# The triangular inverses of a chunked DeltaNet: their 16x16 diagonal blocks on VectorE, three doubling levels left on TensorE

## The chip, the cores and the metric

The kernel runs on one core of a Trainium2 chip. The metric is the device time of one execution in microseconds. Three executions of the kernel before took 828.59, 829.09 and 829.90 us, median 829.09 us.

## The reference

One layer of a streaming encoder over 512 tokens of width 1024, float32: a combined projection; branch A, sliding-window attention; branch B, a gated DeltaNet with 4 heads of dimension 128; a gated merge; cross-attention into 256 memory tokens; a mixture of 32 experts (two per token); three RMSNorms between them. The change is in branch B, whose core is, for each head and each chunk of tokens:

```python
kk  = einsum('bhnld,bhnmd->bhnlm', kc, kc)
lhs = eye(CHUNK) + bc[..., :, None] * kk * decay_strict       # unit lower triangular
rhs = concatenate([bc[..., None] * vc, (bc * gamma)[..., None] * kc], axis=-1)
sol = triangular_solve(lhs, rhs, left_side=True, lower=True, unit_diagonal=True)
u0, w = sol[..., :B_VAL_DIM], sol[..., B_VAL_DIM:]
aqk = einsum('bhnld,bhnmd->bhnlm', qc, kc) * decay_incl
# then a scan over chunks: u = u0 - w @ state; o = ...; state = ...
```

The reference's chunk is 64 tokens. The kernel uses chunks of 128, of which there are four, and forms the inverse of each `lhs` itself.

## The kernel before

The program is one list of jobs (`job_order()`). TensorE runs the jobs strictly in that order; VectorE (DVE), ScalarE (ACT) and GpSimd (POOL) walk the same list, and each does its own part of the jobs that concern it, in the same order. Every job writes one of the eight PSUM banks and has one engine that empties it: `emptied_by(job)` says which, and `ON_ACT` lists the kinds that ACT empties. `bank_index` gives a job the bank that was used longest ago among those not kept back, and TensorE, before a job, waits until the job that held the bank before it (`before_in_bank`) has been emptied (L1397). Each engine sets a step semaphore after an operation and waits for it before its own next one.

Branch B works on pairs of chunks, (0, 1) and then (2, 3), each with four heads of 128x128 (`chunk_pair`). The jobs of a pair are, for chunk a and chunk b in turn:

- `G`: the decay differences. DVE subtracts (L1954), ACT takes the exponential (L1649), POOL masks (L925 strict, L927 inclusive).
- `kk`, `qk`: key-key and query-key products, scaled and masked by DVE into `x` and `aqk` (L1961).
- `tA`: transposes of `x`; DVE makes `a` (L1967). `tk`, `tv`: transposes of k and v, scaled by DVE (L1973, L1974, L1977). `tAT`: transposes of `a`, copied by ACT; POOL then makes the start values `x` and `xt`, which are the inverse of the 2x2 diagonal blocks (L931, L933).
- Doubling levels with block widths 2, 4, 8, 16, 32 and 64: `P` is a product that DVE masks (L1985), `PX` one that DVE subtracts from `xt` (L1991), after which DVE turns `xt` into `x` in 32x32 squares (L1993). Each job waits for the one before it of its own chunk.
- `w`, `u`, `o1`, `S`, `o2`: the scan over the two chunks.

Between these jobs stand 64 pieces of an unrelated projection, gate A: three matmuls of 512 columns each (L1074 to L1076), eight pieces for each of eight outputs. They fill TensorE while it would wait for the chain. `pieces_after(job)` says how many follow a job. All of them use bank 7, and ACT takes a tanh after every eighth (L1630). The weights of the pieces come in chunks through a ring of three; a chunk is split into a high part (ACT, L1516) and a low part (POOL, four operations, L869) ahead of its use, at jobs named in the table `said`.

After branch B come attention, the merge and the cross-attention, all bound to TensorE, and then the experts, whose weights (3 MB each) stream from HBM. The first experts' weights are issued by SP behind jobs of the cross-attention (`cq`, `ck`, `xs`, `xv`, `co`).

Of the kernel before, what the change touches and what calls it, by code (L numbers as in the profile page):

```python
# [33 lines left out]
P = 128  # L34
# [21 lines left out]
RT_SLOT = KD * 36 + 36  # L56
LEVELS = [1, 2, 4, 8, 16, 32, 64]
BANKS = 8
# [14 lines left out]

K_ID, K_INCL, K_STRICT, K_ONES, K_M1T, K_LEVEL = 0, 1, 2, 3, 4, 5
K_COLS = (K_LEVEL + len(LEVELS)) * P
K_IOTA = K_COLS
K_GIOTA = K_IOTA + EXPERTS
# [4 lines left out]
K_HALF = K_DEST + 2 * NT  # L82
K_ALL = K_HALF + 1


def constants():
# [7 lines left out]
    for n, b in enumerate(LEVELS):  # L94
# [3 lines left out]
        if b == 1:  # L98
            c[:, K_M1T * P:(K_M1T + 1) * P] = -m.T - np.eye(P)
            c[:, K_LEVEL * P:(K_LEVEL + 1) * P] = -m - np.eye(P)  # L100
# [93 lines left out]
SOFTMAX_AT = {("gb", 1): 0, ("sc", 2, 0): 1, ("sc", 3, 0): 2, ("gb", 5): 3}  # L194
ON_ACT = {"o2", "tAT", "w", "u", "ty", "ga", "gb", "pt", "pv", "aq", "ak", "av", "cq", "xs", "xp"}

# [57 lines left out]
def program(nc, x, mem, rel_bias_table, norm_mix_g, w_in, a_sink, b_conv_w, b_A_log, b_dt_bias, b_norm_g,  # L254
# [53 lines left out]
    for n, job in enumerate(jobs):  # L308
        gates, routes = at["G", 0] <= n <= at["ga", 7], n >= at["ra", LAST_TILE]
        if job[0] in ("gp", "ga"):  # L310
            bank_index[job] = BANKS - 1
        elif job[0] == "wo":
# [3 lines left out]
        elif job == ("rt", LAST_TILE):  # L316
            bank_index[job] = bank_index["ra", LAST_TILE]
        elif job[0] in LATE_BANKS:
            bank_index[job] = LATE_BANKS[job[0]] + (job[1] if job[0] == "kr" else 0)
        else:  # L320
            kept = unfinished | ({BANKS - 1} if gates else set()) | ({0, 6, 7} if routes else set())
            bank_index[job] = min((b for b in range(BANKS) if b not in kept), key=lambda b: at[held[b]] if b in held else -1)
# [12 lines left out]
    with ExitStack() as ctx:  # L335
# [15 lines left out]
        ring = sb("ring", [P, RING, CHUNK_W])  # L351
        cst = sb("cst", [P, K_SLOT])
        ids = sb("ids", [P, 2 * NT], I32)
# [119 lines left out]
        idx = [cut(1).bitcast(I32) for _ in range(UNROLL)]  # L473
        cut = cutter(cst, K_COLS, K_M1T * P)
        at_slot = [cut(NT * CAP, "p (t s) -> p t s", t=NT) for _ in range(2)]
        own_slot = spare_row.rearrange("p (t h s) -> p t h s", t=NT, h=2)
        own_token = cst[:, K_M1T * P:K_M1T * P + NT * P].rearrange("p (t l) -> p t l", t=NT)
        y_weight = spare_row.rearrange("p (j t l) -> p j t l", j=2, t=2)
        own_gain = [cut(NT), cut(NT)]
        dest_of = [cut(NT * EXPERTS, "p (t e) -> p t e", t=NT) for _ in range(2)]  # L480
        junk_e = cut(EXPERTS)
# [50 lines left out]
        a_ready = sem("a_ready")  # L532
        x0_ready = sem("x0_ready")
        aqk_ready, kside_ready, v_ready = sem("aqk_ready"), sem("kside_ready"), sem("v_ready")
# [132 lines left out]
        def everywhere(v, n):  # L667
# [8 lines left out]
        small = [  # L676
            (cst[:, P:], consts[:, P:K_SLOT]), (rt[:, RT_SLOT:RT_SLOT + CAP + 2 * NT + 1], consts[:, K_SLOT:K_ALL]), (table[0:BUCKETS, :], rel_bias_table),
            (sink, everywhere(a_sink, A_HEADS)), (a_log, everywhere(b_A_log, B_HEADS)),
# [176 lines left out]
        def _(pool):  # L855
# [37 lines left out]
            for job in jobs:  # L893
# [26 lines left out]
                if k == "G":  # L920
# [5 lines left out]
                    for own in range(2) if b else ():  # L926
                        after(pool.tensor_tensor(work["e"][:, own], work["e"][:, own], over_heads(const(K_INCL)), ALU.mult), dec_ready)  # L927
                if k == "tAT":
                    b = c % 2
                    pool.wait_ge(a_ready, c + 1)  # L930
                    after(pool.tensor_tensor(work["x"][:, b], work["a"][:, b], over_heads(const(K_LEVEL)), ALU.mult))  # L931
                    job_empty(pool, job)
                    after(pool.tensor_tensor(work["xt"][:, b], work["at"][:, b], over_heads(const(K_M1T)), ALU.mult), x0_ready)  # L933
                if k == "xs":
# [126 lines left out]
        def _(pe):  # L1061
# [31 lines left out]
            def emit(job):  # L1093
# [135 lines left out]
                if k in ("G", "kk", "qk", "tA", "tk", "tAT", "tv", "w", "u", "o1", "o2", "S", "ty", "P", "PX"):  # L1229
# [11 lines left out]
                    if k == "w":  # L1241
                        job_empty(pe, ("PX", c, len(LEVELS) - 1))
                    if k == "P" and job[2] == 1:
                        pe.wait_ge(x0_ready, c + 1)
                    if k == "P" and job[2] > 1:
                        job_empty(pe, ("PX", c, job[2] - 1))
# [265 lines left out]
        def _(act):  # L1512
            after, _, _, _ = steps(act, step["act"])

# [49 lines left out]
            for n, job in enumerate(jobs):  # L1564
# [206 lines left out]
        def _(dve):  # L1771
# [54 lines left out]
            def choose_experts(c):  # L1826
# [7 lines left out]
                after(ts(oh[1][:, c, :], iota, sel_e[:, c, 1:2], None, ALU.is_equal), oh_ready)  # L1834

            for job in jobs:
                k, o, c = job[0], bank_of(job), job[-1]
# [119 lines left out]
                if k in ("kk", "qk"):  # L1957
                    b, dst, dec = c % 2, *(("x", "a") if k == "kk" else ("aqk", "e"))
                    dve.wait_ge(dec_ready, 4 * (c // 2) + b + (1 if k == "kk" else 3))
                    for h in range(B_HEADS):  # L1960
                        ins = stt(out=work[dst][:, b, h], in0=oh4[:, h], scalar=rk16[:, 4 * c + h:4 * c + h + 1], in1=work[dec][:, b, h], op0=ALU.mult, op1=ALU.mult)  # L1961
                        mark(ins) if h < 3 else after(ins, ap_ready if k == "kk" else aqk_ready)
                    tell(e)
                if k == "tA":

                    for h in range(B_HEADS):
                        ins = stt(out=work["a"][:, c % 2, h], in0=oh4[:, h], scalar=s_bk[:, 4 * c + h:4 * c + h + 1], in1=ident, op0=ALU.mult, op1=ALU.subtract)  # L1967
                        mark(ins) if h < 3 else after(ins, a_ready)
                    tell(e)
                if k == "tk":  # L1970
                    if c == 0:
                        dve.wait_ge(zero_out, 16)
                    after(tt(work["bgk"][:, c % 2], oh4, per_head(s_bgk, c), ALU.mult))  # L1973
                    after(tt(work["kd"][:, c % 2], oh4, per_head(s_kd, c), ALU.mult), kside_ready)  # L1974
                    tell(e)
                if k == "tv":
                    after(tt(work["bv"][:, c % 2], oh4, per_head(s_bv, c), ALU.mult), v_ready)  # L1977
                    tell(e)
# [239 lines left out]
```

## Time and profile before

| | us |
|---|---|
| three executions, median (lowest to highest) | 829.09 (828.59 to 829.90) |
| span of the profiled execution, first to last instruction | 827.4 |
| median less that span | 1.7 |
| TensorE busy | 775.1 (94%) |
| DVE / ACT / POOL busy | 343.8 / 239.2 / 312.3 |
| branch B's two pairs of chunks | 153.6 to 286 |

The profiled execution gives its span alone; its own time is taken to be the span and the 1.7 us beside it. Busy TensorE time counts matmuls as they overlap in the pipeline. Times in the rows count from the start of the span.

### The profile page before, as it was taken

The numbers are of one execution on the slowest core, as the hardware profiler recorded it, in microseconds if no ns is written. First come the engines' busy times: TensorE is split into PE (matmuls) and PEld (weight loads), VectorE is DVE, ScalarE is ACT, GpSimd is POOL, SyncE is SP. The second block draws the span as 40 slices with busy tenths as digits, with TensorE's granted clock in tenths as the row PEclk, the third lists the DMA queues.
The fourth block names the chain that finished last, engine by engine and source line by source line (L and its number), as shares of the span: only waits on it lengthen the run. The fifth ranks groups of instructions, "written<-read, shape, count | busy, mean of one in ns | idle before, by whom it ended". The sixth has DMA issues, their size and how long they took to land.

```text
span 827.4 us, 14485 instructions
## 1 busy us (share of the span) xinstructions
PE 775.1 (94%) x5739; PEld 623.0 (75%) x5739; DVE 343.8 (42%) x767; ACT 239.2 (29%) x417; POOL 312.3 (38%) x354
## 2 busy tenths in 40 slices
PE   5999999999999999999999999998999999988785
PEld 5987788888988877788888887866777777756651
DVE  6466651474575484325512624372222221121126
ACT  5344242112221458632222445331111111110012
POOL 3774434542242244143542454334333333322111
PEclk9999999999999999999999999999999999999998
DMA  9956832402202232446478255679999999999976
GB/s 250 167 108 119 266 66 55 98 2 52 51 1 53 51 102 52 94 102 187 81 157 229 70 173 183 254 282 343 388 388 388 390 387 383 392 386 381 390 299 250
DMA packets 74347, 166.95 MB, mean 202 GB/s; under 512 B 18838, under 2 KB 46310, under 8 KB 66344
## 3 DMA queue, kind: packets, MB, share of 16 engines
q1 hardware_dynamic: 65856, 150.66, 57.7%
q0 software_dynamic: 5392, 9.61, 3.5%
q10 hardware_dynamic: 3032, 5.74, 2.2%
q8 instruction: 47, 0.77, 0.4%
q14 instruction: 20, 0.16, 0.1%
HBM read 157.31 MB, written 16.97 MB: 211 GB/s over the span
## 4 chain that ended last, share of the span: by engine, by line
PE 64%; DMA 25%; DVE 4%; POOL 2%; issue 2%; ACT 2%; SPq 1%; DVEq 0%; POOLq 0%; ACTq 0%
DMA arena<-in_w_exp_up 23%; PE bank L1067 15%; PE bank L1074 13%; PE bank L1076 13%; PE bank L1075 13%; PE bank L1424 2%; DMA arena<-y_half 1%; PE bank L1434 1%; PE bank L1115 1%; PE bank L1225 1%; PE bank L1167 1%; POOL w_low L889 1%; PE bank L1279 1%; POOL xres L927 1%; PE bank L1411 1%
## 5 line engine op out<-in xcount | busy, mean ns | idle before, releaser
L869 POOL TENSOR_TENSOR ring_low<-ring,w_high 128x512 fp32r<-128x512 f32 (+1 forms) x64 | 83.6, 1306 | 124.7 <-ACT w_high L1516 120.7
L1074 PE MATMUL bank<-h_hi,w_high 128*128 128x512 f32 x296 | 122.1, 412 | 0.9 <-ACT arena L1630 0.9
L1075 PE MATMUL bank<-h_lo,w_high 128*128 128x512 f32 x296 | 115.8, 391 | 0.0
L1424 PEld LDWEIGHTS bank<-arena,hT 128*64 128x64 f32 x1728 | 96.6, 136 | 24.1 <-issue 12.5
L1424 PE MATMUL bank<-arena,hT 128*64 128x128 f32 x1728 | 100.7, 274 | 8.2 <-DMA arena<-in_w_exp_up 6.1
L869 POOL TENSOR_TENSOR w_low<-ring,w_high 128x512 fp32r<-128x512 f32 x56 | 75.1, 1341 | 59.9 <-ACT w_high L1516 55.8
L2142 DVE SCALAR_TENSOR_TENSOR rt<-rt,bank 128x128 f32<-128x128 f32 x32 | 9.2, 288 | 175.2 <-ACT rt L1733 175.2
L1516 ACT ACTIVATE w_high<-ring 128x2048 fp32r<-128x2048 f32 (+1 forms) x32 | 58.9, 1839 | 57.1 <-PE bank L1076 37.2
L1074 PEld LDWEIGHTS bank<-h_hi,w_high 128*128 128x128 f32 x296 | 55.7, 188 | 15.2 <-issue 3.5
L1076 PE MATMUL bank<-h_hi,ring_low 128*128 128x512 f32 x168 | 66.1, 393 | 0.0
L1075 PEld LDWEIGHTS bank<-h_lo,w_high 128*128 128x128 f32 x296 | 55.7, 188 | 9.5
L1434 PE MATMUL bank<-arena,rt 128*64 128x512 f32 x216 | 52.3, 605 | 10.3 <-DVE rt L2146 10.3
L990 POOL DMA_INDIRECT y_half<-rows,cst x31 | 31.7, 1021 | 74.0 <-ACT rows L1737 73.2
L1074 PE MATMUL bank<-w_high,h_hi 128*128 128x512 f32 (+1 forms) x144 | 52.6, 365 | 0.5 <-DVE h_lo L2041 0.5
L1076 PE MATMUL bank<-w_high,h_lo 128*128 128x512 f32 (+1 forms) x144 | 51.2, 356 | 0.0
L1737 ACT ACTIVATE rows<-bank 128x512 f32<-128x512 f32 x32 | 19.1, 598 | 108.6 <-PE bank L1434 108.6
L1076 PE MATMUL bank<-h_hi,w_low 128*128 128x512 f32 x128 | 49.9, 390 | 0.0
L1075 PE MATMUL bank<-w_low,h_hi 128*128 128x512 f32 (+1 forms) x128 | 44.8, 350 | 0.0
L1733 ACT ACTIVATE rt<-bank 128x128 f32<-128x128 f32 x32 | 8.9, 278 | 108.2 <-PE bank L1424 105.3
L985 POOL DMA_INDIRECT hT<-h_rows,rt x31 | 30.5, 982 | 24.5 <-POOL rt L980 23.7
L1076 PEld LDWEIGHTS bank<-h_hi,ring_low 128*128 128x128 f32 x168 | 31.5, 188 | 7.4
L1516 ACT ACTIVATE arena<-bank 128x512 f32<-128x512 f32 (+1 forms) x39 | 23.3, 597 | 46.4 <-PE bank L1076 26.1
(325 smaller groups left out, 1368.7 us busy)
## 6 DMA issues: line engine op xcount, KB each, us to landing
arena<-in_w_exp_gate SPq DMA_DIRECT2D x27, 1024.0 KB
arena<-in_w_exp_up SPq DMA_DIRECT2D x27, 1024.0 KB
arena<-in_w_exp_down SPq DMA_DIRECT2D x27, 1024.0 KB
ring<-in_w_in SPq DMA_DIRECT2D x33, 512.0 KB, 6.7
ring<-in_w_exp_gate SPq DMA_DIRECT2D x5, 1024.0 KB
ring<-in_w_exp_up SPq DMA_DIRECT2D x5, 1024.0 KB
ring<-in_w_exp_down SPq DMA_DIRECT2D x5, 1024.0 KB
xres<-in_x SPq DMA_DIRECT2D x8, 512.0 KB, 7.3
```

The source lines that it names most:

```text
L869: after(pool.tensor_tensor(low, full, high, ALU.subtract), w_lo if kk == KD - 2 else step["pool"])
L985: pool.indirect_dma_start(out=xg[:, b % DEEP, :], out_offset=None, in_=h_rows, in_offset=bass.IndirectOffsetOnAxis(ap=idx[b][0:CAP, :], ax ...
L990: pool.indirect_dma_start(out=y_half, out_offset=bass.IndirectOffsetOnAxis(ap=at_y, axis=0), in_=ysb[:, y, :], in_offset=None, bounds_chec ...
L1067: ins = pe.matmul(o, l, r, start=(n == 0), stop=(n == len(pairs) - 1))
L1074: pe.matmul(o, l_hi, r_hi, start=(n == 0), stop=False)
L1075: pe.matmul(o, l_hi, r_lo, start=False, stop=False)
L1076: ins = pe.matmul(o, l_lo, r_hi, start=False, stop=(n == count - 1))
L1424: ins = pe.matmul(bank[CAP * half:CAP * half + CAP, 1, P * n:P * n + P], xgT[:, x, kk, :], w[:, kk, P * half:P * half + P], start=(kk == 0 ...
L1434: ins = pe.matmul(bank[CAP * half:CAP * half + CAP, o, :], hidT[:, CAP * kk:CAP * kk + CAP], down[:, kk, 512 * half:512 * half + 512], sta ...
L1516: after(nc.scalar.activation(o, i, ACT.Copy, scale=scale), s)
L1737: nc.scalar.activation(ysb[:, y, :], bank[:, 4 + b % 2, :], ACT.Copy).then_inc(y_sb, 1)
L2142: nc.vector.scalar_tensor_tensor(out=gated, in0=gate_th, scalar=1.0, in1=bank[:, 1, 0:P], op0=ALU.add, op1=ALU.mult).then_inc(step["dve"], 1)
```

## The change

The 16x16 diagonal blocks of all eight systems of a pair (2 chunks, 4 heads; 8 blocks each, so 64 blocks, each worked in two halves of columns) are inverted by DVE in one routine, `invert_blocks`. ACT first copies the 32x32 diagonal squares out of `a`; DVE turns them, runs 15 steps of forward substitution on tiles of 8n elements per partition (n = 15 down to 1), turns the result back and spreads it into `x` and `xt`. TensorE keeps the levels 16, 32 and 64. The level jobs 2, 4 and 8 go, and so do POOL's two start operations. `tA` moves ahead of `qk`. `tk` and `tv` are now emptied by ACT, head by head. Pieces: eleven after `tv` of the second chunk of a pair, one after `tA` of the first. The pieces alternate between banks 7 and 6, and both are kept back from the other jobs.

```diff
-LEVELS = [1, 2, 4, 8, 16, 32, 64]
+LEVELS = [16, 32, 64]
+BLOCK = 16
...
 def pieces_after(job):
-    if k in ("tA", "tk", "tAT", "tv"):
+    if k == "tv" and job[1] % 2:
+        return 11
+    if k == "tA" and not job[1] % 2:
         return 1
     if k in ("P", "PX") and job[1] % 2:
-        return 1 if job[2] < 5 else 2
-    if job == ("qk", 3):
-        return 1
+        return 1 if job[2] < 1 else 2
     return 2 if k in ("u", "S") or job == ("w", 1) else 0
...
-        for kind in ("G", "kk", "qk", "tA", "tk", "tAT", "tv"):
+        for kind in ("G", "kk", "tA", "qk", "tk", "tAT", "tv"):
             out += [(kind, a), (kind, b)]
-        for n in range(1, len(LEVELS)):
+        for n in range(len(LEVELS)):
...
-ON_ACT = {"o2", "tAT", "w", ...
+ON_ACT = {"o2", "tAT", "tk", "tv", "w", ...
...
-    for n, job in enumerate((("P", 0, 1), ("PX", 0, 5), ("P", 2, 1), ("PX", 2, 5))):
+    for n, job in enumerate((("kk", 0), ("PX", 0, 1), ("kk", 2), ("PX", 2, 1))):
         said["w_in", C_GA + 256 * (n + 1)] = job
...
         if job[0] in ("gp", "ga"):
-            bank_index[job] = BANKS - 1
+            bank_index[job] = BANKS - 1 - job[1] % 2
...
-            kept = unfinished | ({BANKS - 1} if gates else set()) | ...
+            kept = unfinished | ({BANKS - 2, BANKS - 1} if gates else set()) | ...
...
@@ POOL: the start values go
-                if k == "tAT":
-                    ...
-                    after(pool.tensor_tensor(work["x"][:, b], work["a"][:, b], over_heads(const(K_LEVEL)), ALU.mult))
-                    ...
-                    after(pool.tensor_tensor(work["xt"][:, b], work["at"][:, b], over_heads(const(K_M1T)), ALU.mult), x0_ready)
@@ TensorE
+                    if k == "P" and job[2] == 0:
+                        job_empty(pe, ("tAT", c))
                         pe.wait_ge(x0_ready, c + 1)
@@ ACT
+                if k == "tA":
+                    act.wait_ge(a_ready, c + 1)
+                    ...
+                    for lo in range(0, P, TURN):
+                        own = slice(lo, lo + TURN)
+                        copy(by_column[own], work["a"][own, b, :, own], diagonal_ready if lo == P - TURN else step["act"])
+                if k == "tk":
+                    ...
+                    for name, s in (("bgk", s_bgk), ("kd", s_kd)):
+                        for h in range(B_HEADS):
+                            copy(work[name][:, c % 2, h], oh4[:, h], ..., scale=s[:, n:n + 1])
+                    tell(e)
@@ DVE
+            def invert_blocks(pair):
+                after(nc.vector.tensor_copy(solved..., const(K_SEED)))
+                dve.wait_ge(diagonal_ready, 2 * pair + 2)
+                four_times = diagonal.rearrange(...).to_broadcast([P, 2 * BLOCK, 4, 2 * B_HEADS])
+                after(nc.vector.transpose(turned_rows[:, 0:4 * 256], four_times))
+                for j in range(BLOCK - 1):
+                    n = BLOCK - 1 - j
+                    column = own_block[:, :, :, 33 * j + 1:33 * j + 1 + n].to_broadcast([P, 4, 2, n])
+                    below, under = product[:, :, :, j + 1:BLOCK], solved[:, :, :, j + 1:BLOCK]
+                    after(tt(below, column, solved[:, :, :, j:j + 1].to_broadcast([P, 4, 2, n]), ALU.mult))
+                    after(tt(under, under, below, ALU.subtract))
+                after(nc.vector.transpose(by_system, solved...))
+                for b in range(2):
+                    after(tt(blocks, per_chunk[:, b]..., own, ALU.mult), x0_ready)
+                for b in range(2):
+                    after(nc.vector.transpose(work["xt"][:, b]..., work["x"][:, b]...))
...
                 if k in ("kk", "qk"):
                     ...
                     tell(e)
+                    if k == "qk" and not b:
+                        invert_blocks(c // 2)
```

The rest of the diff moves tables and scratch tiles (`cst` grows, the level masks shrink to two, `at_slot`, `own_token` and `dest_of` get other addresses).

## Rows read from the trace of the kernel before

**Rows 1.** The page, part 1: busy time of each engine, its share, instructions.
```profile
PE 775.1 (94%) x5739; PEld 623.0 (75%) x5739; DVE 343.8 (42%) x767; ACT 239.2 (29%) x417; POOL 312.3 (38%) x354
```
**Rows 2.** Stretches: length; busy of PE, PEld, DVE, ACT, POOL; clock; DMA; GB/s.
```profile
153.60:169.50 15.90, 15.20 (x106) 12.88 (x105) 12.04 (x37) 3.06 (x5) 9.54 (x8) 1.00 0.32 67
...
286.00:340.00 54.00, 54.00 (x295) 41.23 (x294) 30.55 (x77) 38.71 (x98) 23.05 (x14) 1.00 0.34 79
600.00:820.00 220.00, 196.59 (x2178) 141.28 (x2174) 51.76 (x124) 28.73 (x63) 60.94 (x107) 1.00 0.97 371
```
**Rows 3.** Timeline (start, length, operation, count): TensorE, level 8 of pair 0.
```profile
179.84 2.27 PE L1067 MATMUL bank<-xres 128*128 128x128 f32 x16
...
182.41 0.40 PE L1076 MATMUL bank<-h_hi,ring_low 128*128 128x512 f32 x1
182.65 1.89 PE L1067 MATMUL bank<-hT,xres 128*128 128x64 f32 x16
...
185.13 1.07 PE L1067 MATMUL bank<-xres 128*128 128x128 f32 x8
```
**Rows 4.** The same timeline: G of pair 0; four transposes and the piece behind them.
```profile
153.61 1.95 PE L1067 MATMUL bank<-cst,tiny 128*128 128x128 f32 x16
...
163.05 0.60 PE L1279 MATMUL bank<-cst,arena 128*128 128x128 f32 x4
163.40 0.48 PE L1074 MATMUL bank<-h_hi,w_high 128*128 128x512 f32 x1
```
**Rows 5.** Timeline of DVE, the groups of pair 0 after G.
```profile
159.48 1.13 DVE L1961 SCALAR_TENSOR_TENSOR xres<-bank,tiny,arena 128x128 f32<-128x128 f32 x4 [0.21 <-POOL arena L925]
...
162.21 1.13 DVE L1961 SCALAR_TENSOR_TENSOR hT<-bank,tiny,xres 128x128 f32<-128x128 f32 x4 [0.24 <-POOL xres L927]
163.48 2.40 DVE L1967 SCALAR_TENSOR_TENSOR arena<-bank,tiny,cst 128x128 f32<-128x128 f32 x8
```
**Rows 6.** Groups of ACT by shape: count, busy, mean ns, idle before.
```profile
L1579 ACT ACTIVATE bank<-xres 128x128 f32<-128x128 f32 x8 | 2.3, 282 | 5.8 <-DVE xres L2006 5.6
```
**Rows 7.** Groups of DVE by shape.
```profile
L1985 DVE TENSOR_TENSOR xres<-bank,cst 128x512 f32<-128x512 f32 x20 | 13.8, 692 | 6.3 <-PE bank L1067 6.1
L1993 DVE STREAM_TRANSPOSE xres<-hT 128x512 f32<-128x512 f32 x16 | 11.4, 711 | 0.5
L1997 DVE STREAM_TRANSPOSE xres<-hT 32x128 f32<-32x128 f32 x8 | 2.4, 303 | 0.3
L1782 DVE TENSOR_TENSOR tiny<-tiny 128x32 f32<-128x32 f32 x3 | 0.6, 193 | 0.1
L1782 DVE TENSOR_TENSOR tiny<-tiny 128x16 f32<-128x16 f32 x3 | 0.5, 175 | 0.1
```
**Rows 8.** Timeline of DVE, small operations that follow one another.
```profile
122.83 0.19 DVE L1783 SCALAR_TENSOR_TENSOR tiny<-tiny 128x32 f32<-128x32 f32 x1
123.06 1.18 DVE L1784 SCALAR_TENSOR_TENSOR tiny<-tiny 128x32 f32<-128x32 f32 x1
```
**Rows 9.** Timeline of POOL, beside Rows 8 and in the pairs.
```profile
122.90 5.44 POOL L869 TENSOR_TENSOR ring_low<-ring,w_high 128x512 fp32r<-128x512 f32 x4 [2.15 <-ACT w_high L1516]
...
159.45 2.66 POOL L927 TENSOR_TENSOR xres<-xres,cst 128x512 f32<-128x512 f32 x2
```
**Rows 10.** Stretches of a microsecond in which TensorE's granted clock was low.
```profile
21.00:22.00 1.00, 0.74 (x6) 0.57 (x5) 0.96 (x2) 0.08 (x1) 0.92 (x2) 0.88 1.30 239
...
23.00:24.00 1.00, 1.00 (x6) 1.00 (x6) 0.97 (x2) 0.91 (x2) 0.92 (x2) 0.50 1.03 421
...
25.00:26.00 1.00, 1.00 (x10) 1.00 (x10) 0.97 (x1) 1.00 (x1) 1.00 (x1) 0.91 1.39 135
```
**Rows 11.** Timelines of pair 2: G, DVE on kk of chunk 3, P of width 16.
```profile
217.45 1.95 PE L1067 MATMUL bank<-cst,tiny 128*128 128x128 f32 x16
...
223.69 1.13 DVE L1961 SCALAR_TENSOR_TENSOR xres<-bank,tiny,arena 128x128 f32<-128x128 f32 x4 [0.23 <-PE bank L1076]
...
249.67 1.60 PE L1067 MATMUL bank<-xres 128*128 128x128 f32 x10
```

More of the change, by code:

```diff
@@ L72 @@
 C_AQ, C_AK, C_BQ, C_BZ, C_AB, C_GA, C_GB = 0, 512, 768, 2304, 2816, 2824, 3848
-K_ID, K_INCL, K_STRICT, K_ONES, K_M1T, K_LEVEL = 0, 1, 2, 3, 4, 5
-K_COLS = (K_LEVEL + len(LEVELS)) * P
-K_IOTA = K_COLS
+K_ID, K_INCL, K_STRICT, K_ONES, K_SEED, K_LEVEL = 0, 1, 2, 3, 4, 5
+K_COLS = (K_LEVEL + 2) * P
+K_BLOCK = K_COLS
+K_IOTA = K_BLOCK + P // BLOCK
 K_GIOTA = K_IOTA + EXPERTS
@@ L83 @@
 K_ALL = K_HALF + 1
+CST_WORDS = K_SLOT + 2 * NT * CAP + 88
 def constants():
@@ L93, in constants @@
     c[:, K_ONES * P:(K_ONES + 1) * P] = 1.0
-    for n, b in enumerate(LEVELS):
+    for n, b in enumerate(LEVELS[:2]):
         blk = i // b
@@ L97, in constants @@
         c[:, (K_LEVEL + n) * P:(K_LEVEL + n + 1) * P] = m
-        if b == 1:
-            c[:, K_M1T * P:(K_M1T + 1) * P] = -m.T - np.eye(P)
-            c[:, K_LEVEL * P:(K_LEVEL + 1) * P] = -m - np.eye(P)
+    column_of, row_of = 4 * (i[:, None] % 32 // 8) + i[None, :] // 32, i[None, :] % BLOCK
+    c[:, K_SEED * P:(K_SEED + 1) * P] = column_of == row_of
+    c[:, K_BLOCK:K_BLOCK + P // BLOCK] = i[:, None] // BLOCK == np.arange(P // BLOCK)
     c[:, K_IOTA:K_IOTA + EXPERTS] = np.arange(EXPERTS)
@@ L194 @@
 SOFTMAX_AT = {("gb", 1): 0, ("sc", 2, 0): 1, ("sc", 3, 0): 2, ("gb", 5): 3}
-ON_ACT = {"o2", "tAT", "w", "u", "ty", "ga", "gb", "pt", "pv", "aq", "ak", "av", "cq", "xs", "xp"}
+ON_ACT = {"o2", "tAT", "tk", "tv", "w", "u", "ty", "ga", "gb", "pt", "pv", "aq", "ak", "av", "cq", "xs", "xp"}
 COPIED_BY_DVE = (("xp", 2, 0), ("xp", 3, 0))
@@ L320, in program @@
         else:
-            kept = unfinished | ({BANKS - 1} if gates else set()) | ({0, 6, 7} if routes else set())
+            kept = unfinished | ({BANKS - 2, BANKS - 1} if gates else set()) | ({0, 6, 7} if routes else set())
             bank_index[job] = min((b for b in range(BANKS) if b not in kept), key=lambda b: at[held[b]] if b in held else -1)
@@ L351, in program @@
         ring = sb("ring", [P, RING, CHUNK_W])
-        cst = sb("cst", [P, K_SLOT])
+        cst = sb("cst", [P, CST_WORDS])
         ids = sb("ids", [P, 2 * NT], I32)
@@ L405, in program @@
         work["p"] = work["e"]
+        cut = cutter(rows[:, :, :].rearrange("p t d -> p (t d)"), 2 * D, A_HEADS * A_KEYS)
+        diagonal, inverse, solved = cut(2 * TURN * B_HEADS), cut(P), cut(P, "p (k u r) -> p k u r", k=4, u=2)
+        product = inverse.rearrange("p (k u r) -> p k u r", k=4, u=2)
+        turned_rows = hT[:, :, :].rearrange("p k t -> p (k t)")[:, 0:2 * (32 * BLOCK + BLOCK)]
         o_sb += [work["bgk"][:, b] for b in range(2)]
@@ L473, in program @@
         idx = [cut(1).bitcast(I32) for _ in range(UNROLL)]
-        cut = cutter(cst, K_COLS, K_M1T * P)
+        cut = cutter(cst, K_COLS, K_SEED * P)
+        dest_of = [cut(NT * EXPERTS, "p (t e) -> p t e", t=NT) for _ in range(2)]
+        cut = cutter(cst, CST_WORDS, K_SLOT)
+        own_token = cst[:, K_SLOT:K_SLOT + NT * P].rearrange("p (t l) -> p t l", t=NT)
         at_slot = [cut(NT * CAP, "p (t s) -> p t s", t=NT) for _ in range(2)]
         own_slot = spare_row.rearrange("p (t h s) -> p t h s", t=NT, h=2)
-        own_token = cst[:, K_M1T * P:K_M1T * P + NT * P].rearrange("p (t l) -> p t l", t=NT)
         y_weight = spare_row.rearrange("p (j t l) -> p j t l", j=2, t=2)
         own_gain = [cut(NT), cut(NT)]
-        dest_of = [cut(NT * EXPERTS, "p (t e) -> p t e", t=NT) for _ in range(2)]
         junk_e = cut(EXPERTS)
@@ L532, in program @@
         a_ready = sem("a_ready")
-        x0_ready = sem("x0_ready")
+        diagonal_ready, x0_ready = sem("diagonal_ready"), sem("x0_ready")
         aqk_ready, kside_ready, v_ready = sem("aqk_ready"), sem("kside_ready"), sem("v_ready")
@@ L676, in program @@
         small = [
-            (cst[:, P:], consts[:, P:K_SLOT]), (rt[:, RT_SLOT:RT_SLOT + CAP + 2 * NT + 1], consts[:, K_SLOT:K_ALL]), (table[0:BUCKETS, :], rel_bias_table),
+            (cst[:, P:K_SLOT], consts[:, P:K_SLOT]), (rt[:, RT_SLOT:RT_SLOT + CAP + 2 * NT + 1], consts[:, K_SLOT:K_ALL]), (table[0:BUCKETS, :], rel_bias_table),
             (sink, everywhere(a_sink, A_HEADS)), (a_log, everywhere(b_A_log, B_HEADS)),
@@ L1242, in emit @@
                         job_empty(pe, ("PX", c, len(LEVELS) - 1))
-                    if k == "P" and job[2] == 1:
+                    if k == "P" and job[2] == 0:
+                        job_empty(pe, ("tAT", c))
                         pe.wait_ge(x0_ready, c + 1)
-                    if k == "P" and job[2] > 1:
+                    if k == "P" and job[2] > 0:
                         job_empty(pe, ("PX", c, job[2] - 1))
@@ L1512, in _ @@
         def _(act):
-            after, _, _, _ = steps(act, step["act"])
+            after, _, tell, _ = steps(act, step["act"])
             def copy(o, i, s, scale=1.0):
@@ L1649, in _ @@
                     after(nc.scalar.activation(work["e"][:, c % 2], work["e"][:, c % 2], ACT.Exp), dec_exp)
+                if k == "tA":
+                    act.wait_ge(a_ready, c + 1)
+                    b = c % 2
+                    by_column = diagonal.rearrange("p (m s) -> p s m", s=2 * B_HEADS)[:, B_HEADS * b:B_HEADS * b + B_HEADS]
+                    for lo in range(0, P, TURN):
+                        own = slice(lo, lo + TURN)
+                        copy(by_column[own], work["a"][own, b, :, own], diagonal_ready if lo == P - TURN else step["act"])
                 if k == "tAT":
                     copy(work["at"][:, c % 2], oh4, e)
+                if k == "tk":
+                    act.wait_ge(coef_ready, 1)
+                    if c == 0:
+                        act.wait_ge(zero_out, 16)
+                    for name, s in (("bgk", s_bgk), ("kd", s_kd)):
+                        for h in range(B_HEADS):
+                            n = 4 * c + h
+                            copy(work[name][:, c % 2, h], oh4[:, h], kside_ready if name == "kd" and h == 3 else step["act"], scale=s[:, n:n + 1])
+                    tell(e)
+                if k == "tv":
+                    for h in range(B_HEADS):
+                        n = 4 * c + h
+                        copy(work["bv"][:, c % 2, h], oh4[:, h], v_ready if h == 3 else step["act"], scale=s_bv[:, n:n + 1])
+                    tell(e)
                 if k == "w":
@@ L1834, in choose_experts @@
                 after(ts(oh[1][:, c, :], iota, sel_e[:, c, 1:2], None, ALU.is_equal), oh_ready)
+            def invert_blocks(pair):
+                after(nc.vector.tensor_copy(solved.rearrange("p k u r -> p (k u r)"), const(K_SEED)))
+                dve.wait_ge(diagonal_ready, 2 * pair + 2)
+                four_times = diagonal.rearrange("p (m o s) -> p m o s", o=1, s=2 * B_HEADS).to_broadcast([P, 2 * BLOCK, 4, 2 * B_HEADS])
+                after(nc.vector.transpose(turned_rows[:, 0:4 * 256], four_times))
+                own_block = turned_rows.rearrange("p (o u c) -> p o u c", o=1, u=2)
+                for j in range(BLOCK - 1):
[4 more added lines that the diff above has]
+                    after(tt(under, under, below, ALU.subtract))
+                by_system = inverse.rearrange("p (s q k) -> p k q s", s=2 * B_HEADS, q=4)
+                after(nc.vector.transpose(by_system, solved.rearrange("p k u r -> p (k u r)")))
+                per_chunk = inverse.rearrange("p (b h o m) -> p b h o m", b=2, h=B_HEADS, o=1)
+                own = cst[:, K_BLOCK:K_BLOCK + P // BLOCK].rearrange("p (o i n) -> p o i n", o=1, n=1).to_broadcast([P, B_HEADS, P // BLOCK, BLOCK])
+                for b in range(2):
+                    blocks = work["x"][:, b].rearrange("p h (i m) -> p h i m", m=BLOCK)
+                    after(tt(blocks, per_chunk[:, b].to_broadcast([P, B_HEADS, P // BLOCK, BLOCK]), own, ALU.mult), x0_ready)
+                for b in range(2):
+                    after(nc.vector.transpose(work["xt"][:, b].rearrange("p h l -> p (h l)"), work["x"][:, b].rearrange("p h l -> p (h l)")))
             for job in jobs:
@@ L1968, in _ @@
                         mark(ins) if h < 3 else after(ins, a_ready)
[L1969 to L1977, printed above, removed]
                     tell(e)
```

3 lines of the change are left out of this document (removed).

## The prediction

> **What bounds the kernel now.** I read four views in this order. The page first: TensorE is busy 94% of the span [rows 1]. Then stretches by stage: TensorE works 15.2 of the 15.9 us ahead of the first doubling level, all of the 54 us behind branch B, and is granted its full clock in both; in the expert stage the DMA share is 0.97 [rows 2]. So up to the experts a microsecond of TensorE's time, work or waiting, is a microsecond of the kernel. The experts' stage starts when the earlier jobs let it (SP issues its first weights behind jobs of the cross-attention), so a shift of the front moves it whole. Third, TensorE's timeline in a doubling level; fourth, DVE's between two jobs, because the change makes TensorE wait for DVE.
>
> **What goes.** One level of a pair takes 5.29 us, from P at 179.84 to the next P at 185.13, of which two pieces are some 1.4 [rows 3]. Three levels a pair go. I don't sum what is removed; I put the moment at which the P of width 16 starts against the new one, since from there on both kernels do the same jobs with the same pieces. Before, that is 185.13 in pair 0 [rows 3], 31.5 us behind the pair's G at 153.61 [rows 4].
>
> **The new front of a pair.** DVE ends `kk` of chunk 1 at 159.48 + 1.13. Its next groups start at 160.84, 162.21 and 163.48 [rows 5]; each is four operations of the same shape, so in the new order these places belong to `tA` of chunk 0, `tA` of chunk 1 and `qk` of chunk 0. So `a` of chunk 1 is there at 162.21 + 1.13 = 163.34, and `qk` of chunk 0 ends at 164.61. ACT's four copies of 128 elements cost 0.28 each [rows 6] and about 0.03 between, 1.25 in all, so with 0.17 for the release they end at 164.75 and DVE goes on at 164.9. The table copy ahead of it (0.2, nearest the 0.175 to 0.30 of rows 7) lies within that wait.
>
> `invert_blocks` then, one after another on DVE, because each operation waits for the last:
> - a transpose of 1024: 512 elements take 0.711, 128 take 0.303 [rows 7], so 1.06 ns an element, and 1.28 with the gap;
> - 30 small operations of 8n elements, n from 15 to 1, 1920 elements in all. 16 elements take 0.175 and 32 take 0.193, 512 take 0.692 [rows 7]: a fixed 0.16 and 1.04 ns an element. They follow one another at 0.23 for 32 elements [rows 8], so 0.035 lies between. 30 x 0.195 + 2.0 = 7.8;
> - the transpose back, 0.34; two products of 512 into `x`, 2 x 0.73; two transposes of 512 into `xt`, 2 x 0.745 [rows 7].
>
> Strides of 33 words and broadcasts are in no row; I take the rows' price and keep, as bounds, nothing more and twice the time of the 1920 elements (+2.0 a pair). A row's fixed price reaches down to 16 elements, so less than this I exclude.
>
> **The wait that this adds.** What is queued behind it on DVE is `qk` of chunk 1: `invert_blocks` is called in the branch of `qk` of chunk 0, and DVE takes jobs in order. So the bank of `qk` of chunk 1 is emptied only after the whole routine. Now the banks. With 6 and 7 kept back, the pair's jobs go round six banks. Counted from G: G, G, kk, kk, tA, tA, qk, qk, tk, tk, tAT, tAT, tv, tv. The fourteenth, `tv` of chunk 1, gets the bank of the eighth, `qk` of chunk 1. TensorE must wait for that bank, and the eleven pieces that could cover the inversion stand behind `tv` of chunk 1 in TensorE's order. They cover nothing. TensorE waits for the whole routine, then runs `tv`, then the pieces, then P. In the kernel before, seven banks were in the round and `qk` of chunk 1 was emptied at once, so this wait has no row; its length follows from the sum.
>
> Without POOL: 164.9 + 1.28 + 7.8 + 0.34 + 1.46 + 1.49 = 177.3, and `qk` of chunk 1 with its gaps 1.3: 178.6. POOL: its four subtractions for the weights (1.36 each, 5.4 in all) now stand at `kk` of chunk 0, behind the masks that end at 162.1 [rows 9], so at 162.1 to 167.5. The small operations start at 166.2. A small operation of DVE that met such a subtraction took 1.18 in place of 0.19 [rows 8, 9]. I charge the overlap, 1.3; bounds 0 and 5.4 (all four meet the routine, if the high part comes late). That gives 179.9, and `tv` of chunk 1 starts at 180.1. TensorE has run out of work at about 165.3, when `tv` of chunk 0 is through (its bank is that of `qk` of chunk 0, emptied at 164.6), so it stands still for 14.8 us.
>
> ACT is no bound: eight and four scaled copies per chunk for `tk` and `tv` are 24 x 0.31 = 7.4, with 1.3 for `tAT` 8.7 us from 164.8 on, over before 175. If the DVE wait were not there, ACT would be next but one, behind `x`.
>
> Behind the wait: `tv`, four transposes, 0.35 from their start to the next job's [rows 4]; eleven pieces of three matmuls, 0.23 to 0.24 apart [rows 3], 7.7. P at 188.15.
>
> **The clock.** The one long low stretch of the front begins while TensorE has gaps (0.74 us busy in the microsecond at 21) and adds up to 3.4 us at 0.50, with TensorE fully busy in it until it is granted its clock again at 25.9 [rows 10]. Nothing in the trace is idle for 14 us, so I expect that the clock is at 1.2 GHz when `tv` resumes, and stays for such a stretch: half the speed for 3.4 us is 1.7 us. Bounds 0 (it stays at 2.4 GHz) and 3.4. The Trainium skill (TensorE: Matmul & The Clock Gate, What's actually happening) speaks against a change that stops TensorE: the throttled state is the default and activity releases it. By that rule the two stretches of 1.7 us are paid; if a wait alone did not lower the clock, the sum would be 3.4 us less. The trace of before shows neither, since it has no such wait.
>
> **The sum.** Pair 0: P at 188.15 + 1.7 = 189.85 against 185.13, +4.7. Pair 2 starts at 217.45, and there DVE's kk of chunk 3 starts 6.24 behind G, not 5.87 [rows 11, 5, 4], so P comes at 217.45 + 36.24 + 0.37 = 254.06 against 249.67 [rows 11]: +4.4. Pieces: from each P of width 16 on both kernels run the same number, but the new kernel has run 12 in each pair ahead of it where the old had 14 and 15, and four are left over behind branch B (the old list had one place to spare). There TensorE is never idle [rows 2], so 4 x 0.70 = +2.8. Together +11.9. The profiled execution's span is 827.4, so 839.3, and with the 1.7 us beside a span 841.0, the same as 11.9 on the median of 829.1.
>
> What costs nothing: the smaller constants table (it lands long before its use; bounds 0 and half a microsecond gained), POOL's start products that go (their engine is not late), `high` and `low` parts at other jobs, as long as the chunk has landed: the ring's slot is free at `aq` 1, ahead of G.
>
> **Rivals.**
> - A, the other side: the cover works, because `tv` of chunk 1 does not wait for the bank of `qk` of chunk 1. Then TensorE runs `tv` and the pieces from 165.3 to 173.4 and stands until `x` of chunk 0 is ready: 164.9 + 1.28 + 7.8 + 1.3 + 0.34 + 0.73 + 0.17 = 176.5. DVE is busy with `xt` and `qk` until 179.9, which holds up the first mask by 1.8, so the level of width 16 runs as if begun at 178.3: -6.8, in pair 2 -7.2, with the pieces left over +2.8: -11.2, 817.9. It decides where the idle time before `tv` is under some 9 us. For it speaks that eleven pieces, 7.7 us, stand ahead of P and would fit into the wait; against it, the order of jobs on DVE and the round of six banks, which I followed job by job. 7%.
> - B, POOL's subtractions meet the small operations in full: 5.4 in place of 1.3 in each pair, +8.2, 849.2. It needs the high part (ACT, 1.9 us behind the exponentials) to come 4 us later than the 160 that I expect. The Trainium skill has a rule for this (SBUF — State Buffer, Who interferes with whom): a DVE instruction with two SBUF inputs contends with a GpSimd instruction that reads SBUF. The 1.18 us of rows 8 agrees; the transposes, with one input, would be spared by that rule. 9%.
> - C, no change: the expert stage takes up what the front loses. For it speaks a DMA share of 0.97 there [rows 2]; against, that its first weights are issued behind jobs of the front. 829. 3%.
>
> **Chances.** The forecast 81%, A 7%, B 9%, C 3%. Bounds around the forecast: clock -3.4 to +3.4, POOL -2.6 to +8.2, elements 0 to +4. Half of them together give 835 to 849, and B's edge is in it. I name 834 to 850; A and C lie outside. Under 0.2% (1.7 us) the measurement can't tell from no change. Faster 0.07, same 0.03, slower 0.90.
>
> **What would show it.** In the profile after: one idle stretch of TensorE in each pair, near 14.8 us, ended by DVE's `qk` of chunk 1 and directly ahead of the transposes of `tv`; eleven pieces behind it, the first ones at a clock of 0.50; 30 small operations in about 7.8 us, with one of them over a microsecond beside POOL's L869; the P of width 16 at 36 us behind G. Wrong: pieces that run while DVE substitutes (A); several long small operations (B); `tv` released by ACT; or an expert stage shorter than before by what the front lost (C).

## The result and the profile after

The changed kernel took 840.32 us in the median of four executions (839.46 to 842.26); the kernel before took 829.50 (828.59 to 829.99) beside it. The ratio is 1.0135, 95% interval [1.0123, 1.0147]: 1.35% slower, where 841.0 us was predicted.

The page's part 1 after, busy time by engine, answers to [rows 1]; the two lines below it are TensorE's busy tenths in 40 slices and its granted clock in the same slices.

```profile
PE 759.8 (90%) x5547; PEld 610.9 (73%) x5547; DVE 338.7 (40%) x793; ACT 263.7 (31%) x481; POOL 302.4 (36%) x346
...
PE   5999999849839999999999999997999999988785
...
PEclk9999999969969999999999999999999999999999
```

TensorE works 15 us less than before and is idle more. Two slices stand out, with a 4 and a 3 in them; in the same two slices the granted clock is down, to 6 tenths. These are the two pairs.

TensorE's timeline (start, length, line, operation, count, in brackets the idle time ahead and what ended it) in pair 0: G, the transposes of `tk` and `tAT` and of `tv` of the first chunk, and on to the P of width 16:

```profile
153.64 1.95 PE L1069 MATMUL bank<-cst,tiny 128*128 128x128 f32 x16
...
164.64 2.35 PE L1282 MATMUL bank<-cst,arena 128*128 128x128 f32 x20
179.88 1.12 PE L1282 MATMUL bank<-cst,arena 128*128 128x128 f32 x4 [12.89 <-DVEq L591]
180.65 0.78 PE L1076 MATMUL bank<-h_hi,w_high 128*128 128x512 f32 x1
181.22 0.63 PE L1077 MATMUL bank<-h_lo,w_high 128*128 128x512 f32 x1
181.65 0.63 PE L1078 MATMUL bank<-h_hi,ring_low 128*128 128x512 f32 x1
...
184.62 0.40 PE L1076 MATMUL bank<-h_hi,w_high 128*128 128x512 f32 x1
184.86 0.39 PE L1077 MATMUL bank<-h_lo,w_high 128*128 128x512 f32 x1
...
190.16 1.95 PE L1069 MATMUL bank<-xres 128*128 128x128 f32 x16
```

The reader is to see three things. Twenty transposes are done at once, five jobs of four; the sixth job, four transposes of `tv` of chunk 1, starts when TensorE has stood still for 12.89 us. The eleven pieces stand behind it. And their first matmuls follow one another at 0.43 us, the later ones at 0.23.

DVE in the same stretch; the small operations between the first two and the last two are left out:

```profile
163.65 1.13 DVE L2008 SCALAR_TENSOR_TENSOR hT<-bank,tiny,xres 128x128 f32<-128x128 f32 x4 [0.43 <-PE bank L1069]
164.92 0.23 DVE L1862 COPY rows<-cst 128x128 f32<-128x128 f32 x1
165.87 1.25 DVE L1865 STREAM_TRANSPOSE hT<-rows 128x1024 f32<-128x1024 f32 x1 [0.72 <-ACT rows L1519]
167.15 0.61 DVE L1871 TENSOR_TENSOR rows<-hT,rows 128x120 f32<-128x120 f32 x1
167.79 0.28 DVE L1872 TENSOR_TENSOR rows<-rows 128x120 f32<-128x120 f32 x1
...
174.85 0.17 DVE L1871 TENSOR_TENSOR rows<-hT,rows 128x8 f32<-128x8 f32 x1
175.06 0.17 DVE L1872 TENSOR_TENSOR rows<-rows 128x8 f32<-128x8 f32 x1
175.27 0.39 DVE L1874 STREAM_TRANSPOSE rows<-rows 128x128 f32<-128x128 f32 x1
175.69 1.42 DVE L1879 TENSOR_TENSOR xres<-rows,cst 128x512 f32<-128x512 f32 x2
177.15 1.46 DVE L1881 STREAM_TRANSPOSE hT<-xres 128x512 f32<-128x512 f32 x2
178.64 1.13 DVE L2008 SCALAR_TENSOR_TENSOR hT<-bank,tiny,xres 128x128 f32<-128x128 f32 x4
```

The last row is `qk` of chunk 1. It ends at 179.77, and TensorE's `tv` begins at 179.88. `x` had been ready since 177.11.

Stretches (length; busy of PE, PEld, DVE, ACT, POOL; clock; DMA share; GB/s) around it:

```profile
167.00:180.00 13.00, 0.12 (x1) 0.12 (x2) 11.53 (x40) 7.43 (x19) 0.62 (x1) 0.65 0.00 0
180.00:181.00 1.00, 1.00 (x5) 1.00 (x6) 0.00 (x0) 0.00 (x0) 0.00 (x0) 0.50 0.00 0
...
184.00:185.00 1.00, 1.00 (x4) 0.77 (x4) 0.00 (x0) 0.00 (x0) 0.00 (x0) 0.70 0.00 0
```

Pair 2, TensorE, answers to [rows 11]:

```profile
222.04 1.95 PE L1069 MATMUL bank<-cst,tiny 128*128 128x128 f32 x16
...
248.77 1.11 PE L1282 MATMUL bank<-cst,arena 128*128 128x128 f32 x4 [13.20 <-DVEq L591]
...
258.76 1.95 PE L1069 MATMUL bank<-xres 128*128 128x128 f32 x16
```

### The profile page after: what moved, and what is told of

Same layout as the page of the kernel before. It is cut to its first block, busy times and chain, and to the rows that moved or that the text cites. A ratio compares the mean times of both kernels' runs of the same rounds, so it can differ in the third digit from the quotient of the medians.

```text
span 840.5 us, 14135 instructions
## 1 busy us (share of the span) xinstructions
PE 759.8 (90%) x5547; PEld 610.9 (73%) x5547; DVE 338.7 (40%) x793; ACT 263.7 (31%) x481; POOL 302.4 (36%) x346
## 4 chain that ended last, share of the span: by engine, by line
PE 63%; DMA 23%; DVE 8%; ACT 2%; POOL 2%; issue 2%; SPq 0%; ACTq 0%; DVEq 0%; POOLq 0%
PE bank L1076 13%; PE bank L1078 13%; PE bank L1077 13%; DMA arena<-in_w_exp_up 13%; PE bank L1069 12%; DMA ring<-in_w_exp_up 8%; PE bank L1427 3%; PE bank L1437 2%; DMA hT<-h_rows,rt 1%; DMA h_rows<-rows 1%; DVE rows L1871 1%; PE bank L1510 1%; DVE rows L1872 1%; PE bank L1117 1%; PE bank L1227 1%
## 5 line engine op out<-in xcount | busy, mean ns | idle before, releaser
L1078 PE MATMUL bank<-h_hi,ring_low 128*128 128x512 f32 x168 | 67.8, 404 | 0.0
L1076 PEld LDWEIGHTS bank<-h_hi,w_high 128*128 128x128 f32 x296 | 56.7, 191 | 14.8 <-issue 3.5
L1437 PE MATMUL bank<-arena,rt 128*64 128x512 f32 x216 | 53.1, 613 | 10.4 <-DVE rt L2186 10.4
```

The lines of the kernel that those rows point to most:

```text
L1076: pe.matmul(o, l_hi, r_hi, start=(n == 0), stop=False)
L1078: ins = pe.matmul(o, l_lo, r_hi, start=False, stop=(n == count - 1))
L1437: ins = pe.matmul(bank[CAP * half:CAP * half + CAP, o, :], hidT[:, CAP * kk:CAP * kk + CAP], down[:, kk, 512 * half:512 * half + 512], sta ...
```

## The experiments

All are the changed kernel with the edit shown. The kernel before was timed beside them: 828.86 us beside the first four, 829.27 beside the last three, 829.50 beside the changed kernel. So a difference to the changed kernel's 840.32 holds to some 0.6 us. Theory W is the wait of TensorE for the bank of `qk` of the second chunk. Rival L says that the length of DVE's routine itself sets the time, and that the pieces would not fit beside it in whatever order.

**The routine called one job later.**

```diff
-                    if k == "qk" and not b:
+                    if k == "qk" and b:
                         invert_blocks(c // 2)
```

> The changed kernel with one word changed: the routine that inverts the blocks is called behind qk of the second chunk of a pair, not ahead of it. Theory W (TensorE loses its time to the bank of that qk, which tv of the second chunk must have): the bank is emptied at about 166, tv and its eleven pieces run beside the inversion and end by 175, and P of width 16 starts when x is ready, near 177.0 in pair 0 where the changed kernel has 190.16; its first mask is held up 0.8 us by the transposes of xt. That is -12.3 and -12.1 in the two pairs, about 816 us, and less than before the change. Rival L (the length of VectorE's chain itself sets the time, and the pieces would not fit beside it whatever the order): x comes a little later than now, nothing is gained, 839 to 842 us.

Measured: 816.58 us (814.51 to 818.47), ratio to the kernel before 0.9856 [0.9839, 0.9873]. TensorE in pair 0:

```profile
166.20 0.66 PE L1282 MATMUL bank<-cst,arena 128*128 128x128 f32 x4 [0.60 <-DVEq L591]
176.88 2.02 PE L1069 MATMUL bank<-xres 128*128 128x128 f32 x16 [2.41 <-DVE xres L1879]
179.82 1.97 PE L1069 MATMUL bank<-hT,xres 128*128 128x64 f32 x16 [0.22 <-DVE xres L2025]
```

`tv` waits 0.60 us, and P starts 13.3 us sooner than at 190.16. What it waits for now is `x` itself. L is refuted: the pieces run beside the inversion, and TensorE then stands for 2.4 us more. The whole loss of 1.35%, and a gain of 1.44% that it hid, turn on one job's place.

**The pieces ahead of the waiting job.**

```diff
-    if k == "tv" and job[1] % 2:
+    if k == "tv" and not job[1] % 2:
         return 11
```

> The changed kernel with the eleven pieces behind tv of the first chunk of a pair instead of the second. The order on VectorE and the wait for the bank stay. Theory W: the pieces run in the wait, up to about 174.7; TensorE still stands some 5 us until tv of the second chunk gets its bank at 179.9, and P starts at 180.3 instead of 190.16, up to 1.7 us later if the clock is low again there: -8.2 to -9.9 a pair, 820.5 to 824, I say 822 us. Rival L: 839 to 842 us.

Measured: 824.93 us (824.10 to 826.68), ratio 0.9953 [0.9939, 0.9968]. The wait is still there, shorter by what was put into it:

```profile
180.21 1.11 PE L1282 MATMUL bank<-cst,arena 128*128 128x128 f32 x4 [5.64 <-DVEq L591]
181.11 3.08 PE L1069 MATMUL bank<-xres 128*128 128x128 f32 x16
184.73 1.89 PE L1069 MATMUL bank<-hT,xres 128*128 128x64 f32 x16
```

Here the low clock falls on P itself, 3.08 us for 16 matmuls. From `tv` to the first PX it is 4.52 us, where `tv` (0.35) and the 2.48 us from P to PX of the changed kernel (190.16 to 192.64) make 2.83: the 1.7 us allowed for. In all 15.4 us less than the changed kernel, a little under W's 16.4 to 19.8, and so 0.9 us above the expected 824: the wait of pair 0 ended 0.3 us later than I put it, and the low clock cost all that was allowed for in pair 0 and 2.1 us in pair 2 (4.89 us from `tv` to the first PX).

**Seven banks, as before the change.**

```diff
-            bank_index[job] = BANKS - 1 - job[1] % 2
+            bank_index[job] = BANKS - 1
...
-            kept = unfinished | ({BANKS - 2, BANKS - 1} if gates else set()) | ...
+            kept = unfinished | ({BANKS - 1} if gates else set()) | ...
```

> The changed kernel with the bank rule of before: all pieces in bank 7, seven banks for the other jobs, so that tv of the second chunk takes the bank of qk of the first. Order and pieces as in the changed kernel. Theory W: no wait for qk of the second chunk; tv runs at 167, but the ninth piece needs the tanh of the first eight, which ACT takes only behind its copies for tk and tv, at about 177.5; pieces end at 180.4 and P starts there, not at 190.16: -9.7 a pair, 821 us, up to 824 if the clock falls in the wait of 5 us. Rival L: 839 to 842 us.

Measured: 825.86 us (824.41 to 826.44), ratio 0.9959 [0.9946, 0.9973]. The wait for `qk` is gone from the trace though DVE's order is untouched, and the one expected in its place is there, for ACT's tanh of the first eight pieces (L1633):

```profile
178.13 0.80 PE L1076 MATMUL bank<-h_hi,w_high 128*128 128x512 f32 x1 [5.76 <-ACT arena L1633]
182.50 1.95 PE L1069 MATMUL bank<-xres 128*128 128x128 f32 x16
```

So the bank is the link: with another bank for `tv`, the same order costs 14.5 us less. And with a single bank for the pieces another wait stands in the same place. The time is 1.9 us above the expected 824, because P came at 182.50 and not at 180.4. The wait ended at 178.1, not 177.5, and the four pieces behind it took 4.37 us, where 2.8 were expected: the granted clock was 0.50 until about 181.4.

**Half of the steps.** Seven of the fifteen steps of the substitution are left out, so the inverse is not the right one.

```diff
-                for j in range(BLOCK - 1):
+                for j in range(0, BLOCK - 1, 2):
```

> The changed kernel with every second step of the substitution left out (8 of 15 steps, 16 of 30 small operations), so the inverse is not the right one. The steps left out take 0.93 us for their elements and 14 x 0.195 us fixed, 3.7 us a pair. Theory W: TensorE waits for the end of VectorE's routine, so all of it comes back: 7.3 us less, 833 us. Rival L says the same; a rival that puts the loss on ACT's copies or on the clock alone says no more than 1 us less, 839 us or more. A pair's idle stretch would be 3.7 us shorter than the 12.9 and 13.2 us of the changed kernel.

Measured: 832.87 us (832.52 to 834.33), ratio 1.0048 [1.0035, 1.0062], 7.45 us less than the changed kernel, where 7.3 was expected. The idle stretch fell from 12.89 to 10.77, less than 3.7, because TensorE ran out of work earlier here, at 165.33 and not 166.99; `tv` started 3.8 us sooner. In pair 2 it fell from 13.20 to 9.70. Pair 0:

```profile
162.98 2.35 PE L1282 MATMUL bank<-cst,arena 128*128 128x128 f32 x20
176.09 1.12 PE L1282 MATMUL bank<-cst,arena 128*128 128x128 f32 x4 [10.77 <-DVEq L591]
```

Each microsecond of DVE's routine is one of the kernel, which a loss on ACT or on the clock would not give.

**TensorE kept busy in the wait.**

```diff
+                if job in (("tv", 1), ("tv", 3)):
+                    job_empty(pe, ("aq", 3) if job[1] == 1 else ("ga", 3))
+                    for _ in range(54):
+                        pe.matmul(bank[:, BANKS - 2, :], h_hi[:, 0, 0:P], h_hi[:, 0, :], start=True, stop=True)
                 if before_in_bank[job] and ...:
                     job_empty(pe, before_in_bank[job])
```

> The changed kernel with 54 matmuls of 512 columns that nobody reads, into the bank of the second output of gate A, put ahead of TensorE's wait for the bank of qk of the second chunk: 54 x 0.23 = 12.4 us of work inside the 12.9 to 13.2 us in which TensorE stands still. The wait ends where it did. If the low clock behind the wait costs its own time, tv and the eleven pieces take 8.05 us instead of 10.28 and 9.99, -2.2 and -1.9 us: 836.2 us. If the clock has no part in it, or matmuls run no slower at the lower one, 840.3 us stays. If the added matmuls outlast the wait, it is more than 840.3 us.

Measured: 836.63 us (835.68 to 836.90), ratio 1.0086 [1.0072, 1.0100]: 3.7 us less than the changed kernel, for 12 us of work added in each pair. The wait ends where it did, and what stands behind it is shorter:

```profile
180.01 0.66 PE L1282 MATMUL bank<-cst,arena 128*128 128x128 f32 x4 [0.97 <-DVEq L591]
188.12 1.95 PE L1069 MATMUL bank<-xres 128*128 128x128 f32 x16
```

8.11 us from `tv` to P, against 10.28 in the changed kernel. The stretches of this kernel:

```profile
167.00:180.00 13.00, 12.04 (x54) 9.60 (x52) 11.66 (x40) 7.43 (x19) 0.53 (x1) 1.00 0.00 0
180.00:185.00 5.00, 4.99 (x24) 4.19 (x25) 0.00 (x0) 1.47 (x4) 0.00 (x0) 1.00 0.01 2
```

The clock stays at 1.00, 2.4 GHz; in pair 2 it is 8.11 us too. So the low clock behind the waits cost 2.2 and 1.9 us in the traces and 3.7 us in the medians, a third of the loss of 10.8.

**Thirteen pieces.** The edit of e1_qk_first and:

```diff
     if k == "tv" and job[1] % 2:
-        return 11
+        return 13
```

> The kernel of e1_qk_first with thirteen pieces instead of eleven behind tv of the second chunk, so that none is left over behind branch B. In e1_qk_first TensorE still stands 2.41 us and 1.68 us ahead of P of width 16; two pieces take 1.4. If the wait for x has room for them, the four pieces left over (2.8 us) come back whole: 816.6 - 2.8 = 813.8 us. If the weights or the tanh of these pieces come too late there, nothing is gained: 816 to 818 us.

Measured: 812.04 us (811.53 to 813.55), ratio 0.9796 [0.9782, 0.9810]. TensorE's wait ahead of P shrank from 2.41 to 1.03 us, and the four pieces left over are gone. 4.5 us below e1_qk_first; 1.8 more than expected, which e1's own spread of 4 us covers. In the two profiled executions the attention's first scores of the second tile start 3.1 us sooner (271.11 against 274.20) and the span is 2.5 us shorter, near the expected 2.8.

**The mask earlier.** The edits of e6_thirteen_pieces, and the transpose into `xt` of the second chunk behind the first mask:

```diff
-                for b in range(2):
-                    after(nc.vector.transpose(work["xt"][:, b]..., work["x"][:, b]...))
+                turn_back(0)                     # turn_back(b) is the same transpose, of chunk b
...
                         after(tt(work["p"][:, b], oh4, over_heads(const(K_LEVEL + job[2])), ALU.mult), e)
+                        if job[2] == 0 and not b:
+                            turn_back(1)
```

> The kernel of e6_thirteen_pieces with the second transpose into xt moved behind the mask of the first P of width 16, so that VectorE masks 0.7 us earlier and the first PX starts 0.7 us earlier in each pair (in e1_qk_first PX waits 0.22 us for the mask, behind a P and piece that end at 179.6; so at most 0.9 can be had, and the piece behind P allows 0.2 of it). By the timeline 0.2 to 0.7 a pair: 812.4 to 813.4 us where e6_thirteen_pieces has 813.8 us. If the pieces already cover the mask, no difference.

Measured: 811.40 us (809.78 to 814.13), ratio 0.9786 [0.9765, 0.9807]. From P to the first PX it is 2.56 us (176.86 to 179.42) instead of 2.95 (176.70 to 179.65), 0.4 a pair, but the times of the two kernels overlap: no difference is shown. Both beat the kernel before by about 2%.

## Why the prediction was right

**The wait.** Its place, its cause and its order were as predicted: TensorE stops ahead of `tv` of chunk 1, DVE's `qk` of chunk 1 releases it, and the pieces stand behind. The start of `tv` was put at 180.1 and came at 179.88. That the bank is the cause is shown twice over: e1_qk_first moves its release, e3_seven_banks gives `tv` another bank, and each removes the wait. TensorE stood for 12.89 us and not for 14.8, because in this execution it ran out of work at 166.99 and not at 165.3: `qk` ran at a low clock (see the last section). That changes nothing in the time, since the end of the wait counts and not its start; in e4_half_the_steps, where `qk` ran at the full clock, the work ended at 165.33.

**Two terms were off, and one made up for the other.** The start of the inversion was put at 164.9 and came at 165.87. ACT's copies for `tA` took 0.44 us each and not 0.28; with gaps, eight of them hold ACT from 162.03 to 165.75. Their shape is 32x128, from SBUF to SBUF; the row I took [rows 6] is a copy of 128x128. Against that, POOL's subtractions cost 0.33 us in pair 0 (the first small operation took 0.61, the second, of the same size, 0.28) and not 1.3, since three of the four were over by then. That the two make up for each other is no mere luck: the small operation that met the last subtraction ended 0.15 us behind it (167.76 and 167.61), so a later start of the inversion left less to wait for. The prediction has the small operations free of POOL at 166.2 + 1.3 = 167.5; the trace has 167.15 + 0.33 = 167.5. In pair 2 it was the table copy that met the subtractions, 1.27 us for 0.23:

```profile
233.78 1.27 DVE L1862 COPY rows<-cst 128x128 f32<-128x128 f32 x1
235.09 1.25 DVE L1865 STREAM_TRANSPOSE hT<-rows 128x1024 f32<-128x1024 f32 x1
236.37 0.28 DVE L1871 TENSOR_TENSOR rows<-hT,rows 128x120 f32<-128x120 f32 x1
```

A copy has one input, yet it met POOL here: a subtraction had begun at 233.70, 0.08 us ahead of it. The Trainium skill (SBUF — State Buffer, Who interferes with whom) counts copies among the instructions that can enter a mode in which they take the port pair shared with GpSimd. The traces agree as far as they go: in the eight profiles with the routine this copy took 0.97 to 1.28 us in six pairs, each time begun early in a subtraction and ended about 0.1 us behind it, and 0.23 to 0.25 us in the other ten. In which mode it ran no trace shows. I had priced it as hidden. Most of it was: ACT's last copy ended at 234.51, and with the 0.12 us of pair 0 the transpose could have started at 234.63, so it cost some 0.5 us, an estimate from these rows.

**The small operations.** 30 of them took 8.08 us (167.15 to 175.23), 0.33 of that POOL's, so 7.75 where 7.8 was predicted; in pair 2, clear of POOL, they took 7.75 (236.37 to 244.12). The column stride of 33 words and the broadcasts cost nothing that shows in these times; the bound of +2.0 was not needed. The transpose of 1024 took 1.25, with the gap 1.28, as worked out.

**The clock.** 1.7 us a pair were predicted; `tv` and the pieces took 10.28 and 9.99 instead of 8.11, 2.2 and 1.9. The rate was right, half the clock and about half the speed (pieces' matmuls 0.43 apart, not 0.23); but the low stretch behind the wait lasted to 184.6, 4.7 us, in pair 2 4.1 us, instead of 3.4 [rows 10]. Behind the shorter waits of pair 0 of e2_pieces_before_tv_b, e3_seven_banks and e4_half_the_steps it lasted 3.3, 3.3 and 2.9 us. So one low stretch of the kernel before gave a fair size, and that it fits no better is chance. (The prediction also has the clock back at 25.9 there; by the mean of 0.91 in that microsecond it was back at 25.2. The 3.4 us stand.)

**The sum.** P of width 16 came at 190.16 and 258.76; predicted were 189.85 and, with the first pair's shift, 254.06 + 4.7 = 258.8. So the +9.1 of the two pairs is right, though terms of it cancel: the P of pair 0 came 0.3 us late, and from it to the G of pair 2 the changed kernel took 31.88 us, where the kernel before took 32.32. The four pieces left over were to cost 2.8, and only 1.97 is seen from the P of pair 2 to the attention's first scores of the second tile (after, then before; stretches as above):

```profile
258.76:299.60 40.84, 40.77 (x286) 35.39 (x284) 18.07 (x32) 11.69 (x27) 9.48 (x8) 1.00 0.25 52
249.67:288.54 38.87, 37.98 (x271) 32.80 (x270) 18.35 (x34) 10.10 (x29) 10.19 (x8) 1.00 0.25 53
```

The step that failed is "from each P of width 16 on both kernels run the same number", with nothing but the four pieces left over to pay for. Three things differ. TensorE runs fifteen matmuls more, which is five pieces: the place that the old list had to spare is filled now, and it cost 0.7 us. Against that, with one bank for all pieces the kernel before waited once for the tanh of the eight pieces before,

```profile
264.49 0.50 PE L1074 MATMUL bank<-h_hi,w_high 128*128 128x512 f32 x1 [0.75 <-ACT arena L1630]
```

and with two banks that wait is gone: between the same two jobs (the 64x64 products of the last level) lie 2.65 us and not 3.67. And the level of width 16 takes 2.48 us from P to PX and not 2.80, because `x` of both chunks is ready when it starts. I had not priced the second bank as a gain, nor the start of the level. With that, +11.1 reached the experts' stage in the profiled executions (first L1437 at 576.0, before L1434 at 564.9), and +10.8 the medians, where +11.9 was predicted; that the time itself is met within 0.7 us owes 0.4 to the kernel before, which took 829.50 beside the changed one and not 829.09. The experts' stage was not shorter than before, 264.5 us against 262.5 in the profiled executions (the changed kernel's was its slowest of four, and what the 2.0 us are was not looked into), so rival C is out.

**The range.** Its lower end follows from no one rule: the bounds below the forecast, 3.4 + 2.6, give 835 when taken whole and 838 when halved, while the 849 above is half of 3.4 + 8.2 + 4. The measured time lies inside either way.

**The rivals.** A's mechanism, with the cover in place, is e1_qk_first: A gave 817.9, it took 816.6. That the change can gain is shown; the changed kernel does not, because of the bank. B's price did not occur.

## What to carry to other kernels

When work is moved to an engine that also empties buffers, list what is queued behind it there, then who reuses those buffers; an in-order engine stops at the first such reuse, and filler placed behind that point fills nothing. Filler must stand ahead of the instruction that waits, and a routine must stand behind the last release that others need before its result. A stop of TensorE costs its length and the slow stretch behind it; here that was a sixth more in pair 0 (2.2 us for 12.9) and a seventh in pair 2 (1.9 for 13.2).

## What was not expected of the hardware

With `qk` moved behind `tA`, TensorE also stands for 2.07 us behind `kk`, and in the changed kernel's profile its clock then falls to 0.50 for some 3.4 us, with TensorE busy:

```profile
157.00:160.00 3.00, 0.93 (x9) 0.77 (x8) 1.85 (x8) 2.54 (x2) 2.84 (x3) 1.00 1.09 214
160.00:161.00 1.00, 0.97 (x5) 0.52 (x5) 0.85 (x4) 0.00 (x0) 0.92 (x2) 0.85 0.06 10
161.00:162.00 1.00, 1.00 (x6) 1.00 (x6) 0.94 (x4) 0.00 (x0) 1.00 (x1) 0.50 0.00 0
```

In the kernel before, whose gap there is 0.28 us, the clock stayed at 1.00 [rows 2]. The eight profiles with the new order have sixteen such gaps, of 2.07 to 2.09 us in pair 0 and 2.42 to 2.44 us in pair 2. Behind eleven of them the clock falls to 0.50 for about 3.4 us. Behind the other five it does not: pair 0 of e1_qk_first and of e4_half_the_steps, pair 2 of e5_busy_in_the_wait, both pairs of e6_thirteen_pieces (`qk`'s 16 matmuls in 1.95 us, where the changed kernel's took 3.11). So such a gap is followed by a low clock at some times and not at others, in the same kernel; what decides it was not tried. It cost nothing, since TensorE waits for DVE there anyway. ACT's scaled copies out of PSUM with a scale per partition took 0.37 us for 128 elements, 0.40 apart, where 0.31 was assumed; hidden as well.
